# Hybrid encoder step: the fourth tile's transposes move to TensorE, and the order of the last tiles is changed

**Trace summary.** The page is one execution under the profiler, slowest core; times in us unless marked ns, Lnnn a source line. Parts: engine busy times, 40 slices in busy tenths (PEclk is TensorE's granted clock), DMA queues, the critical chain, the costliest instruction groups (busy, mean ns, idle before and its releaser), DMA issues.

```text
span 1265.3 us, 22145 instructions; the slowest of 8 cores (1258.8 to 1265.3 us)
## 1 busy us (share of the span) xinstructions
PE 1186.2 (94%) x8238; PEld 572.1 (45%) x8238; DVE 729.5 (58%) x1668; ACT 648.0 (51%) x992; POOL 474.5 (38%) x517
## 2 busy tenths in 40 slices
PE   5899799999999999999999999999999999799875
PEld 2454354444444444444444444444444444344432
DVE  2775455555655566556566655555555676466533
ACT  2675353654555555455555555545555555345441
POOL 3743122433444433343443344423334444333500
PEclk9899899999999999999999999999999999899987
DMA  9999423333333333334333333333333344533510
GB/s 182 199 176 168 63 59 75 83 68 61 83 75 70 73 83 78 79 79 83 68 65 79 83 82 63 72 75 78 83 78 72 67 94 91 119 87 95 77 39 8
DMA packets 175307, 108.04 MB, mean 85 GB/s; under 512 B 154080, under 2 KB 159328, under 8 KB 172736
## 3 DMA queue, kind: packets, MB, share of 16 engines
q1 hardware_dynamic: 157664, 72.51, 25.0%
q0 software_dynamic: 17536, 34.12, 17.4%
HBM read 80.56 MB, written 21.50 MB: 81 GB/s over the span
## 4 chain that ended last, share of the span: by engine, by line
PE 76%; DMA 11%; DVE 5%; POOL 3%; issue 2%; SPq 1%; ACT 1%; DVEq 0%; ACTq 0%; POOLq 0%
PE psmm L201 67%; DMA actT<-mbuf 5%; PE pss L201 5%; PE pso L201 4%; DMA actT<-zs 3%; POOL st L191 2%; DMA xb<-xe 1%; SPq L191 1%; DMA kaT<-qkn 1%; DVE xb L191 1%; DVE psmm L191 1%; DVE mbuf L191 1%; DMA identb<-ident 1%; DVE qkn L191 1%; POOL zs L191 1%
## 5 line engine op out<-in xcount | busy, mean ns | idle before, releaser
L201 PE MATMUL psmm<-W_in,xT 128*128 128x512 bf16 (+1 forms) x2848 | 649.1, 371 | 7.7 <-ACT tg L191 7.7
L201 PEld LDWEIGHTS psmm<-W_in,xT 128*128 128x128 bf16 x2848 | 254.1, 98 | 271.3 <-issue 15.7
L191 ACT ACTIVATE ET<-pss 128x1024 bf16<-128x1024 f32 x220 | 224.7, 1021 | 202.7 <-PE pss L201 191.1
L191 POOL TENSOR_TENSOR st<-st,mhalf 128x8 f32<-128x8 f32 (+1 forms) x174 | 225.7, 1309 | 205.3 <-DVE st L191 204.3
L191 POOL TENSOR_TENSOR zs<-ont,zs 128x256 bf16<-128x256 f32 x132 | 89.2, 676 | 249.3 <-DVE ont L191 247.9
L191 ACT ACTIVATE tg<-psmm,st 128x512 bf16<-128x512 f32 x132 | 90.3, 687 | 157.1 <-PE psmm L201 157.1
L191 DVE SCALAR_TENSOR_TENSOR psmm<-tg,psmm 128x512 f32<-128x512 bf16 x66 | 45.5, 691 | 153.0 <-PE psmm L201 152.9
L201 PE MATMUL psmm<-W_out,actT 128*128 128x512 bf16 x528 | 124.1, 387 | 8.4 <-DMA actT<-mbuf 7.6
L201 PE MATMUL psmm<-W_pg,actT 128*128 128x512 bf16 x528 | 123.2, 387 | 5.5 <-DMA actT<-mbuf 4.3
L191 DVE TENSOR_TENSOR qkn<-psmm,st 128x512 bf16<-128x512 f32 (+1 forms) x137 | 82.9, 606 | 77.9 <-POOL st L191 75.8
L191 DVE SCALAR_TENSOR_TENSOR xb<-psmm,xb 128x512 f32<-128x512 f32 x132 | 90.3, 684 | 24.2 <-PE psmm L201 23.9
(11 more groups left out here) (104 smaller groups left out, 1194.4 us busy)
## 6 DMA issues: line engine op xcount, KB each, us to landing
y<-xb SPq DMA_DIRECT2D x32, 512.0 KB, 2.8
xb<-xm SPq DMA_DIRECT2D x29, 512.0 KB, 4.0
W_in<-w_in POOLq DMA_DIRECT2D x10, 1024.0 KB, 28.0
xT<-xmT POOLq DMA_DIRECT2D x28, 256.0 KB, 4.0
xb<-xe POOLq DMA_DIRECT2D x2, 1536.0 KB, 13.5
pT<-pmT POOLq DMA_DIRECT2D x32, 64.0 KB, 2.7
W_out<-w_out POOLq DMA_DIRECT2D x2, 1024.0 KB, 65.4
W_pg<-w_pg POOLq DMA_DIRECT2D x2, 1024.0 KB, 62.5
```

What stands on the lines that cost most here:

```text
L191: inst = getattr(e, method)(*[_res(a_) for a_ in args], **{k_: _res(a_) for k_, a_ in kw.items()})
L201: last = getattr(e, m)(*[_res(a_) for a_ in a], **{k_: _res(a_) for k_, a_ in k.items()})
```

**Starting point.**

| what | before |
|---|---|
| median of 3 runs | 1260.99 us (1260.1 to 1263.64) |
| profiled execution, its own time | 1266.89 us |
| its span on the slowest core (cores: 1258.8 to 1265.3) | 1265.3 us |
| PE / DVE / ACT / POOL busy | 1186.2 / 729.5 / 648.0 / 474.5 us |
| granted TensorE clock, mean by core | 0.977 to 0.980 |
| chain that ended last, shares | PE 76%, DMA 11%, DVE 5%, POOL 3%, issue 2% |
| moved by DMA | 108.04 MB |

**Task.**

```python
CHUNK, HEAD_DIM, D_MODEL = 64, 64, 1024   # prompt 2 x 16384 rows, 8 samples of 64 rows
def layer(h, p, caches):
    u = rms_norm(h, g_in) @ w_in            # 5376 columns
    qa, ka, va, za, qb, kb, vb, zb, ga, gb = split(u)   # QK-norm on qa, ka, qb, kb
    # mixer A: own chunk + 2 before, ALiBi penalty, a sink per head; 8 q heads on 2 kv heads
    # mixer B: own chunk + 8 before, learned bias by clipped distance; 8 heads
    oa, ob = band_attention(A), band_attention(B)       # a sample attends to its cache and itself
    a = (oa * silu(za)) @ w_o_win
    b = (ob * silu(zb)) @ w_o_band
    h = h + (sigmoid(ga) * a + sigmoid(gb) * b) @ w_out
    gate = sigmoid(rms_norm(h, g_ple) @ w_ple_gate)
    return h + gate * (p @ w_ple)
# outputs: y of prompts and samples, the last rows of k and v of the prompts,
# and of each sample the k and v of (cache + new rows), cut to the last 128 and 512 rows
```

**Patch.**

- `dmaT` holds from the fifth main tile (n = 4) on, so that the fourth (n = 3) is transposed on TensorE.
- The four copies of old cache rows leave `stage_C`; they become `cache_copies`, which waits for the last write of tile 31's `xb`.
- The sample's attention is written down ahead of tile 31's dense stage, and it works on the 64 real queries in place of 128 (`NQ`, `HQ`): scores, exponentials, bias multiplications and output sums. The gate columns ("gh") of the projections of tile 31 and of the sample come behind the attentions.
- Operations from tile 29 on (`tail_from`) are ranked by the longest path that still follows them, not by position.

```diff
+        for o in reversed(allops):
+            o.path = o.cost + o.lat + 0.1 + max((u.path for u in o.users), default=0.0)
+            if o.order >= self.tail_from:
+                o.prio = self.n + 4000.0 - o.path
...
-        t["dmaT"] = t["kind"] == "main" and t["n"] >= 3
+        t["dmaT"] = t["kind"] == "main" and 4 <= t["n"] < NT
...
+        NQ = 64 if kind == "sample" else 128
+        HQ = 4 * NQ
+
+        def heads(ap2):
+            return ap2.rearrange("p (h q) -> p h q", q=128)[:, :, 0:NQ]
...
-                    calls.append(("matmul", (obank[:, hq * 65:(hq + 1) * 65],
-                                             E[:, hh * 512 + hq * 128:hh * 512 + (hq + 1) * 128], rhs),
+                    calls.append(("matmul", (obank[0:NQ, hq * 65:(hq + 1) * 65],
+                                             E[:, hh * HQ + hq * NQ:hh * HQ + (hq + 1) * NQ], rhs),
...
-                        calls.append(("matmul", (ps_s[:, hh * 512:(hh + 1) * 512], kaT[hh * 64:(hh + 1) * 64, sl, :],
-                                                 qaT[par][hh * 64:(hh + 1) * 64, :]), dict(start=True, stop=True)))
+                        calls.append(("matmul", (ps_s[:, hh * 512:hh * 512 + HQ], kaT[hh * 64:(hh + 1) * 64, sl, :],
+                                                 heads(qaT[par][hh * 64:(hh + 1) * 64, :])), dict(start=True, stop=True)))
...
-                    S.ins("act", "activation", out=E[:], in_=ps_s[:], func=AF.Exp, r=["pss0"], w=[eres], est=1.04)
+                    if NQ == 128:
+                        e_ap, s_ap = E[:], ps_s[:]
+                    else:
+                        e_ap = E[:, 0:2 * HQ].rearrange("p (a b) -> p a b", a=2)
+                        s_ap = ps_s[:].rearrange("p (a b) -> p a b", a=2)[:, :, 0:HQ]
+                    S.ins("act", "activation", out=e_ap, in_=s_ap, func=AF.Exp, r=["pss0"], w=[eres],
+                          est=0.19 + 0.0066 * NQ)
...
-        S.ins("sp", "dma_start", out=kws[0:64, :], in_=ckw[64:128, :], dma=("kvc", 1))
-        S.ins("sp", "dma_start", out=vws[0:64, :], in_=cvw[64:128, :], dma=("kvc", 1))
-        S.ins("sp", "dma_start", out=kbs[0:448, :], in_=ckb[64:512, :], dma=("kvc", 1))
-        S.ins("sp", "dma_start", out=vbs[0:448, :], in_=cvb[64:512, :], dma=("kvc", 1))
         yield
+
+    def cache_copies(behind):
+        S.ins("sp", "dma_start", out=kws[0:64, :], in_=ckw[64:128, :], r=behind, dma=("kvc", 1))
+        S.ins("sp", "dma_start", out=vws[0:64, :], in_=cvw[64:128, :], r=behind, dma=("kvc", 1))
+        S.ins("sp", "dma_start", out=kbs[0:448, :], in_=ckb[64:512, :], r=behind, dma=("kvc", 1))
+        S.ins("sp", "dma_start", out=vbs[0:448, :], in_=cvb[64:512, :], r=behind, dma=("kvc", 1))
...
-    for k in range(4, len(porder)):
+    for k in range(4, len(porder) - 2):
         t = porder[k]
+        if t["n"] == NT - 3:
+            S.tail_from = S.n
         P(t)
         issue_pload(t)
-        if t is samp:
-            S.cur = ("C", t["li"])
-            for _ in stage_C():
-                pass
         A(t)
-        if k + 2 < len(porder):
-            issue_loadT(porder[k + 2], gated(t))
-            issue_load(porder[k + 2], behind=gated(t))
+        issue_loadT(porder[k + 2], gated(t))
+        issue_load(porder[k + 2], behind=gated(t))
         Z(t)
+    t = porder[-2]
+    P(t, "xqz")
+    issue_pload(t)
+    A(t)
+    P(t, "gh")
+    P(samp, "xqz")
+    issue_pload(samp)
+    S.cur = ("C", samp["li"])
+    for _ in stage_C():
+        pass
+    A(samp)
+    Z(t)
+    cache_copies([f"xb{t['li'] % NXB}"])
+    P(samp, "gh")
+    Z(samp)
```

More of the change, by code:

```diff
@@ L92 @@
     __slots__ = ("eng", "fn", "deps", "dma", "signal", "val", "sem", "order", "cost", "lat", "users", "ndeps",
-                 "ready", "start", "tag", "prio", "arr", "pre", "bufs")
+                 "ready", "start", "path", "tag", "prio", "arr", "pre", "bufs")
 class Sched:
@@ L750, in finish @@
             def finish(hh):
-                o3 = obank[:, 0:260].rearrange("p (h e) -> p h e", e=65)
+                o3 = obank[0:NQ, 0:260].rearrange("p (h e) -> p h e", e=65)
                 q0 = 4 * (onc[0] % 2)
-                on, onres = ont[onc[0] % 2][:], f"on{onc[0] % 2}"
+                on, onres = ont[onc[0] % 2][0:NQ, :], f"on{onc[0] % 2}"
                 onc[0] += 1
                 rdr = f"st_rd{q0}"
-                rd = stq[:, q0:q0 + 4]
+                rd = stq[0:NQ, q0:q0 + 4]
                 if mixer == "A":
-                    S.ins("dve", "tensor_tensor", out=rd, in0=o3[:, :, 64], in1=esink[:, 4 * hh:4 * hh + 4],
+                    S.ins("dve", "tensor_tensor", out=rd, in0=o3[:, :, 64], in1=esink[0:NQ, 4 * hh:4 * hh + 4],
                           op=ALU.add, r=[ores, "esink"], w=[rdr])
@@ L762, in finish @@
                     S.ins("dve", "reciprocal", out=rd, in_=o3[:, :, 64], r=[ores], w=[rdr])
-                S.ins("dve", "tensor_scalar", out=rd, in0=rd, scalar1=rx, scalar2=None, op0=ALU.mult,
+                S.ins("dve", "tensor_scalar", out=rd, in0=rd, scalar1=rx[0:NQ, :], scalar2=None, op0=ALU.mult,
                       r=[rdr, rxr], w=[rdr])
-                S.ins("dve", "tensor_tensor", out=v3(on, 64), in0=o3[:, :, 0:64], in1=bc3(rd, 64), op=ALU.mult,
+                S.ins("dve", "tensor_tensor", out=v3(on, 64), in0=o3[:, :, 0:64], in1=rd.unsqueeze(2).to_broadcast([NQ, 4, 64]), op=ALU.mult,
                       r=[ores, rdr], w=[onres], est=0.42)
@@ L768, in finish @@
                     yc = hh * 256
-                    z_ap = v3(zs[par][:, yc:yc + 256], 64)
+                    z_ap = v3(zs[par][0:NQ, yc:yc + 256], 64)
                 else:
-                    z_ap = zs[par][:, 512:1024].rearrange("p (hq two d) -> p two hq d", two=2, d=64)[:, hh]
+                    z_ap = zs[par][0:NQ, 512:1024].rearrange("p (hq two d) -> p two hq d", two=2, d=64)[:, hh]
                 S.ins("pool", "tensor_tensor", out=z_ap, in0=v3(on, 64), in1=z_ap, op=ALU.mult,
@@ L791, in stage_A @@
                         for hh in range(2):
-                            calls.append(("matmul", (ps_s[:, hh * 512 + hq * 128:hh * 512 + (hq + 1) * 128],
+                            calls.append(("matmul", (ps_s[:, hh * 512 + hq * NQ:hh * 512 + (hq + 1) * NQ],
                                                      kbT[hh * 64:(hh + 1) * 64, sl, hq * 128:(hq + 1) * 128],
-                                                     qbT[par][hh * 64:(hh + 1) * 64, hq * 128:(hq + 1) * 128]),
+                                                     qbT[par][hh * 64:(hh + 1) * 64, hq * 128:hq * 128 + NQ]),
                                           dict(start=True, stop=True)))
@@ L802, in stage_A @@
                 else:
-                    S.ins("act", "activation", out=E[:], in_=ps_s[:], func=AF.Exp, r=["pss0"], w=[eres], est=1.04)
-                if rel >= -1:
-                    S.ins("dve", "tensor_tensor", out=E[:], in0=E[:], in1=tab[:, (rel + 1) * 1024:(rel + 2) * 1024],
-                          op=ALU.mult, r=[eres, tres], w=[eres], est=0.65)
-                if mixer == "B" and rel == -4:
+                    if NQ == 128:
[5 more added lines that the diff above has]
+                          est=0.19 + 0.0066 * NQ)
+                if rel >= -1:
+                    if NQ == 128:
+                        e_ap, t_ap = E[:], tab[:, (rel + 1) * 1024:(rel + 2) * 1024]
+                    else:
+                        e_ap, t_ap = v3(E[:, 0:2 * HQ], NQ), heads(tab[:, (rel + 1) * 1024:(rel + 2) * 1024])
+                    S.ins("dve", "tensor_tensor", out=e_ap, in0=e_ap, in1=t_ap,
+                          op=ALU.mult, r=[eres, tres], w=[eres], est=0.15 + 0.0042 * NQ)
+                if mixer == "B" and rel == -4 and NQ == 128:
                     S.ins("pool", "memset", v3(E[0:64, :], 128)[:, :, 64:128], 0.0, r=[eres], w=[eres], est=0.5)
```

**Predicted.** The prediction took busy TensorE to set the time through the middle, with gains only where it starves, near 130 us and in the last 80 us. Sum: 1261 - 6 - 13 = 1242 us, between 1233 and 1251.

**After the run.** New time over old: 1.0036, so close to no change.

| | before | after |
|---|---|---|
| median of 20 runs | 1259.76 us | 1264.18 us |
| ratio after / before | | 1.0036, 95% interval 1.0024 to 1.0048 |
| profiled execution, its own time | 1266.89 us | 1260.53 us |
| its span on the slowest core | 1265.3 us | 1258.7 us |
| granted TensorE clock by core | 0.977 to 0.980 | 0.991 to 0.996 |

The executions behind the two profiles happen to lie the other way round than the medians (1260.53 us is the shortest of the changed kernel's 20 runs, 1266.89 us is well over the median of before), so their whole spans are not compared here; single stretches of them are. Some executions of either kernel take some per cent longer, with the cores of one die at a lower granted clock: the ratios leave them out, the medians do not.

A forecast was written before the change was run, and what follows sets the result against it.

The forecast's parts named there:

- The step that failed: Through the middle of the kernel TensorE is busy and sets the time, so nothing was expected to change there.
- The head: Near 130 us: tile 3's DMA transpose goes, and with it TensorE's 7.71 us idle and slow matmuls; 6 us counted.
- The end: Last 80 us: sample's attention listed ahead, on half the queries, so its dense chain begins some 13 us earlier.
- The term for the copies: At tile 31: copies fill DMA, TensorE waits 3.15 us, then runs cold; moving them behind gives 4 of 13 us.
- The other side, as named: From tile 29: late-DMA operations ahead of ready matmuls, copies outlast the sample's store, no head gain; 1268 us, slower 0.03.

The follow-up runs named there:

- the new end alone: The changed kernel with tile 3 back on DMA transposes and the scheduler's two old estimates for main tiles (1.04, 0.65): 1228.37 us, ratio 0.9735 to the kernel before.

**Why the prediction was wrong.**

The prediction was 1242 us, between 1233 and 1251, faster with a chance of 0.94; measured were 1264.18 us against 1259.76, slower by 0.36%.

**The step that failed: "I expect nothing to change" in the middle, where "TensorE is busy and sets the time".** No instruction of the tiles 4 to 27 was altered, and from this it was concluded that their time would stay. But the instruction lists of these tiles are written by a scheduler that simulates the whole kernel from its first operation on. When tile 3's transposes moved to another engine and the estimate for the exponential moved from 1.04 to 1.0348, the simulated times shifted, and the lists of the middle went from one order that every tile repeats to a cycle of three different orders. That is the main cause of the measured outcome: the 23 tiles between the stores of tiles 3 and 26 took 850.3 us in place of 813.3 (37.0 us more), while head and end together gave 41.5 us. (These are two single executions, in which the changed kernel is 4.5 us ahead; by the medians it is 4.4 us behind. The stretches give the sizes, not the sign.) It was shown from both sides. With nothing but that one estimate changed in the old kernel, a cycle of three tiles appeared and the kernel took 1299.42 us, 2.98% more than before; with nothing but tile 3's transposes moved, one appeared too, and it took 1292.11 us. (The estimate for the bias multiplication, which went from 0.65 to 0.6876, was not changed by itself.) With the whole change in place but the middle's lists put back into the old order, it took 1226.92 us, 2.66% less than before.

**How the order costs time.** An engine takes its list strictly in order, and the new lists place the product with `W_out` where its operand, transposed by DMA, hasn't landed. TensorE's waits for transposed `mbuf` and `zs` between 200 and 1040 us rose from 11.7 to 34.2 us in the profiled cores, and its whole idle time between the two landings, as the median of the cores, from 10.8 to 39.4 us. That is 28.6 of the 37.0 us. Most of the rest is TensorE's busy time, some 7 us more with 16 more matmuls between the landings; it is not divided further. The Trainium skill says the same of the list: in "TensorE: Matmul & The Clock Gate", section "Step-by-step: what each phase is for", only weight loads are pulled ahead, while "The MATMULs themselves stay in program order". The trace agrees: a wait of 1.52 us stands in front of a product with `W_out` at 720.78, and TensorE starts no other matmul in it. The transposes kept their 2.5 to 2.6 us from issue to landing. Why the scheduler's model accepts such an order stays open: it has 1.2 us for the issue of a transpose and 1.9 us from there to the landing, 3.1 us together, so its transposes are not too short.

**The head (6 us predicted).** The mechanism was right: the gap of 7.71 us and the half-clock matmuls after it vanished, and tile 3's y landed 12.6 us earlier in the profile. Two other executions of the old head had 220.0 and 220.6 us rather than the 223.5 us of the first profile, so 9 to 10 us is the better reading. What of it reached the end differed: with tile 3 alone moved the kernel took 7.3 us less than with the estimate alone changed (both have a cycle of three, but their ends differ by 5.5 us too), and the whole change with the old middle's lists took 1.5 us less than the new end alone, which is no measurable difference.

**The end (13 us predicted, 4 of them for moving the copies).** It gave more than twice that: from the landing of tile 26's y to the end of the span it took 195.7 us in place of 224.6, and the new end alone made the kernel 2.65% faster (1228.37 us). The sample's attention listed ahead was the right mechanism and was sized too small. Counted from the landing of tile 30's y, the sample's second half was transposed 18.9 us earlier (29.8 us behind it in place of 48.7, medians of the cores), not 13, and the dense chain from there took 26.9 us in place of 25.8, the same within some 1 us, as predicted.

The term for the copies was misread. The prediction saw the DMA engines full (share 0.99) at 1186 to 1200 us, while tile 31's operand was transposed, and laid it to the copies; it was mostly the sample's cache loads, which the change does not move behind. The copies had landed by 1087.5 us, because the scheduler had put them into tile 28. There, beside them, transposed `zs` took 10.7 us from issue to landing in place of 2.4, TensorE waited 7.66 us, and the next eight matmuls ran at half clock (3.57 us in place of 1.89): some 9 us, ahead of the last 80 us, which were all that the prediction's sum looked at. In all three kernels measured with the new end this loss is gone, and it is most of the 11.3 us that were gained between the landings of tile 26's y and tile 30's. The wait of 3.15 us at tile 31 that the prediction did count went away too, but not because of the copies, which were not there: that part of the term was luck. No run moved the copies alone. How the rest divides between the ranking by longest path, the new order of the sample's work and the halved attention was not measured one by one.

**The other side, as named (1268 us).** That was: ranking by longest path puts an operation whose DMA lands late ahead of ready matmuls, and the copies outlast the last store. It had the right mechanism, a late transposed operand ahead of ready matmuls in a fixed list, but at the wrong place (only the tiles from 29 on) and from the wrong part of the change, and so it got a chance of 3%.

**What to carry to other kernels.**

Where a list scheduler orders the instructions from modelled times, any edit is an edit of every tile behind it: compare the lists of untouched stretches of the two kernels before forecasting "no change" for them, and look for a rewritten estimate as carefully as for a rewritten instruction. To judge the change itself, hold the order of the untouched part fixed, by ranks from the old schedule; without that one measures the luck of the order, which here was worth 37 us against some 34 us of real gain. Read from the trace when an operation ran, not from where it is written: copies written down last ran in tile 28, some 100 us before tile 31's dense stage, and cost time there. A steady order found by tuning is fragile, so it is safer to write it down than to hope that the scheduler finds it again.

**What the runs showed of the hardware that was not expected.**

A transpose by DMA of a 128x512 operand lands 2.4 to 2.6 us (medians) after its issue in the middle; the four of tile 3 in the kernel before, issued while the weights were loading, took 9.2 to 15.6 us, and the one of tile 28 beside the copies of cache rows 10.7 us. On TensorE eight blocks of 128x128 took 0.61 us in the same kernel, at 145.06 us.

A wait of TensorE of 1.52 us in the middle did not cost clock: the sixteen matmuls behind it took 3.63 us, against 3.62 us with no wait ahead, while after 7.66 us in tile 28 eight took 3.57 us in place of 1.89, which is the lower of the two levels (1.2 in place of 2.4 GHz). Ahead of tile 31's product with `W_ob` in the kernel before it went either way: eight matmuls took 1.89 us after a wait of 2.56 us on one core and 3.57 us after 3.67 us on another. The mean granted clock of a core between the stores of tiles 3 and 26 was 0.996 to 1.0 before and 0.994 to 1.0 after, so the clock had little part in the middle's loss.
